# A ring of three 1 MB weight units instead of four in a three-block transformer kernel

**Trace summary.** One profiled execution on the slowest core, in us unless ns is written; L12 is line 12 of the kernel. 1 busy time (PEld: TensorE's weight loads), 2 busy tenths in 40 slices (PEclk: granted clock), 3 DMA queues, 4 the chain that ended last, 5 costly groups with the idle time before them and its releaser, 6 DMA issues.

```text
span 3732.7 us, 53454 instructions
## 1 busy us (share of the span) xinstructions
PE 3539.7 (95%) x22454; PEld 3026.8 (81%) x22454; DVE 2241.4 (60%) x3270; ACT 1582.5 (42%) x2140; POOL 111.7 (3%) x165
## 2 busy tenths in 40 slices
PE   7999989888997998999999999999999999999998
PEld 6877877666886877887888888888877888888887
DVE  5566654555756655655667645665676766546644
ACT  3454332323453344433454434444444444434444
POOL 2000000000011000000010000001100000000000
PEclk8999999999997999999999999999999999999999
DMA  5544422222662554543556656665554456556653
GB/s 176 177 162 135 139 95 96 80 88 94 214 190 82 172 167 124 158 146 115 177 182 183 192 185 187 185 190 190 169 158 148 157 169 192 190 183 186 193 185 125
DMA packets 587353, 591.45 MB, mean 158 GB/s; under 512 B 20887, under 2 KB 581351, under 8 KB 587112
## 3 DMA queue, kind: packets, MB, share of 16 engines
q1 hardware_dynamic: 587112, 588.04, 50.4%
HBM read 581.68 MB, written 6.32 MB: 158 GB/s over the span
## 4 chain that ended last, share of the span: by engine, by line
PE 70%; DVE 8%; ACT 3%; issue 2%; DMA 1%; SPq 0%; POOL 0%; ACTq 0%; DVEq 0%
PE gp L2246 42%; PE gp L2252 22%; PE sidep L1002 2%; DVE w_parts L2176 2%; ACT w_parts L2169 2%; PE sidep L514 1%; DVE stage L1901 0%; DMA high<-bias_rows 0%; PE sidep L1521 0%; PE sidep L1522 0%; DVE x_parts L2041 0%; DVE high L1901 0%; ACT lo_half L1817 0%; PE sidep L1221 0%; DVE stage L1897 0%
## 5 line engine op out<-in xcount | busy, mean ns | idle before, releaser
L2176 DVE TENSOR_TENSOR w_parts<-ring,w_parts 128x1024 fp32r<-128x1024 f32 x1084 | 1331.7, 1237 | 941.0 <-ACT w_parts L2169 939.6
L2169 ACT ACTIVATE w_parts<-ring 128x1024 fp32r<-128x1024 f32 x1084 | 1133.7, 1055 | 1062.1 <-PE gp L2252 954.6
L2246 PE MATMUL gp<-x_parts,w_parts 128*128 128x512 f32 x5856 | 1549.9, 404 | 32.1 <-issue 13.6
L2246 PEld LDWEIGHTS gp<-x_parts,w_parts 128*128 128x128 f32 x5856 | 1067.2, 193 | 235.9 <-issue 29.6
L2252 PEld LDWEIGHTS gp<-x_parts,w_parts 128*128 128x128 f32 x5856 | 802.1, 193 | 63.5 <-DVE w_parts L2176 6.0
L2252 PE MATMUL gp<-x_parts,w_parts 128*128 128x256 f32 x5856 | 843.4, 287 | 3.8 <-DVE w_parts L2176 3.8
L2246 PE MATMUL gp<-ff_parts,w_parts 128*128 128x512 f32 x2816 | 717.3, 396 | 4.7 <-ACT w_parts L2169 4.7
L2246 PEld LDWEIGHTS gp<-ff_parts,w_parts 128*128 128x128 f32 x2816 | 505.5, 188 | 101.7 <-ACT w_parts L2169 5.6
L2252 PEld LDWEIGHTS gp<-ff_parts,w_parts 128*128 128x128 f32 x2816 | 385.6, 188 | 32.0
L2252 PE MATMUL gp<-ff_parts,w_parts 128*128 128x256 f32 x2816 | 395.1, 282 | 0.0
L1817 ACT ACTIVATE lo_half<-gp 128x512 f32<-128x512 f32 x255 | 152.3, 597 | 486.5 <-PE gp L2252 486.5
(11 more groups left out here) (369 smaller groups left out, 1692.8 us busy)
## 6 DMA issues: line engine op xcount, KB each, us to landing
ring<-w_in SPq DMA_DIRECT2D x220, 1024.0 KB, 5.2
ring<-w_ff SPq DMA_DIRECT2D x128, 1024.0 KB, 5.8
ring<-w_up SPq DMA_DIRECT2D x64, 1024.0 KB, 5.8
ring<-w_down SPq DMA_DIRECT2D x64, 1024.0 KB, 5.7
ring<-w_out SPq DMA_DIRECT2D x48, 1024.0 KB, 5.7
ring<-w_branch_rwkv SPq DMA_DIRECT2D x8, 1024.0 KB, 5.5
ring<-w_branch_attn SPq DMA_DIRECT2D x8, 1024.0 KB, 5.7
gate_scratch<-stage SPq DMA_DIRECT2D x16, 256.0 KB, 2.0
```

The lines of the kernel that those rows point to most:

```text
L2169: act.activation(w_parts[:, q % PARTS, 0], ring[:, u % RING, SLOT * (q % 2):SLOT * (q % 2) + SLOT, :], ACT.Copy).then_inc(high_split, 1)
L2176: v.tensor_tensor(w_parts[:, q % PARTS, 1], ring[:, u % RING, SLOT * (q % 2):SLOT * (q % 2) + SLOT, :], w_parts[:, q % PARTS, 0].bitcast(F ...
L2246: pe.matmul(gp[:, k % 2, j, :, :], w_parts[:, q % PARTS, 0, c, j * P:(j + 1) * P], operand(s, b, SLOT * n + c), start=(n == 0 and c == 0), ...
```

**Starting point.**

| what | value |
|---|---|
| time, median of 3 (lowest to highest) | 3726.41 us (3726.21 to 3733.36) |
| the profiled execution, its own time | 3734.39 us |
| its span on the core | 3732.7 us |
| PE (TensorE) busy | 3539.7 us (95%) |
| DVE (VectorE) busy | 2241.4 us (60%) |
| ACT (ScalarE) busy | 1582.5 us (42%) |
| DMA, mean over the span | 158 GB/s, ring and other loads 50.4% of 16 engines |
| chain that ended last | PE 70%, DVE 8%, ACT 3%, issue 2%, DMA 1% |
| reading gates back (16 loads of 256 KB) | 4.9 us from issue to landing, median |

**Task.**

```python
def first_block(...):
    h = _rms_norm(x, pre_norm_g[l])
    proj = h @ w_in[l]                          # 2048 x 12288
    ...
    u_r = y_r @ w_branch_rwkv[l]
    u_a = y_a @ w_branch_attn[l]
    merged = (jax.nn.sigmoid(m_r + b_merge[l, 0]) * u_r
              + jax.nn.sigmoid(m_a + b_merge[l, 1]) * u_a)
    o = merged @ w_out[l]
    x = x + _rms_norm(o, post_norm_g[l])
...
# second and third block, beside their mixers:
    x = x + jnp.einsum('btc,cd->btd', merged, w_out[l])
    ff = jnp.square(jax.nn.relu(jnp.einsum('btd,df->btf', h2, w_ff1[l])))
    x = x + jnp.einsum('btf,fd->btd', ff, w_ff2[l])
```

**Modification.** The ring holds three units, 3 MB, instead of four. Everything in the program that names `RING` follows it: the tile, the number of semaphores, the units loaded at the start, and the wait of a load, which is now for the unit three back instead of four back. In SyncE's loop unit u is now issued at position 2(u-3) and no longer at 2(u-4).

```diff
 UNIT = 8
 SLOT = 4
-RING = 4
+RING = 3
 PARTS = 3
```

**Predicted.** The prediction took TensorE, busy for 95% of the span, to bound the kernel. It added 1.2 us for the branch section to 3726.4 us, giving 3727.6 us, with a range of 3721 to 3738 us.

**Effect.** The kernel needs nearly the same time, 0.14% less.

With three units the kernel took 3724.64 us (median of 20 runs, 3721.18 to 3732.93), the kernel before 3730.44 us in the same comparison (median of 20, 3724.78 to 3739.31). The ratio is 0.9986, with a 95% interval of 0.998 to 0.9992: faster by 0.14%, about 5 us. That is small, but clear of noise, and it is not the way that was forecast.

A forecast was written before the change was run, and what follows sets the result against it.

The forecast's parts named there:

- the start and the other side loads: At the kernel's start and the other side loads, the lost lead seemed to fit into the margin; no time was added.
- The steady stretches: Weight loads at full pace: about 5.5 us of margin stay where 11 us stood, so these stretches keep their time.
- The branch section: At its start the gates are read back before the next unit, so TensorE begins one slot about 1.2 us later.
- The way to slower: More such places pay, each followed by a lower-clock slot: six at 2.8 us give 3743 us; over 0.2% slower 14%.

**Why the prediction was wrong.**

The forecast was a loss of 1.2 us, from 3726.4 to 3727.6 us; measured was a gain of 0.14% (0.08% to 0.20%), about 5 us, from 3730.44 to 3724.64 us. The size was within the 0.2% that had been given 82%, and the time within the range of 3721 to 3738 us, but the direction was wrong, and the gain came from a place to which the prediction had given nothing.

**What made the kernel faster.** At the start SyncE issues the third and, with a ring of four, the fourth weight unit, and only then the LoRA weights, five small loads of 1.5 MB together for two low-rank projections. All of them go through SyncE's one queue. With three units one read of 1 MB less stands ahead of the LoRA loads; VectorE's work on the LoRA weights begins at 31.67 us instead of 34.67, and TensorE, which idled 3.57 us for it, doesn't idle (0.25 us in a second trace). The next slot's high part, which ran at 3.78 us behind the idle time, takes 2.19 us. In sum, the low part of that slot begins at 45.20 us instead of 49.78: 4.6 us. The chip showed that this is the cause. With four units and only the fourth one issued behind the LoRA loads the ratio was 0.9986 (0.9977 to 0.9995), that of the whole change. With three units and a spare 1 MB read in the fourth one's place it was 0.9999 (0.9987 to 1.0011) and, run once more, 0.9995 (0.9983 to 1.0006). With two spare reads it was 1.0004 (0.9995 to 1.0013), and TensorE idled 5.21 us.

**The step that failed.** The prediction said that "the start and the other side loads seem to fit into the margin". Of the start it asked only whether each weight unit would still arrive in time, so it could find a loss there and no gain. The unit taken out of the first issues was wanted late (the copy of its first slot ran at 41.67 us), while the loads behind it were wanted at once. The trace of before had both numbers: VectorE idle 4.87 us until the last LoRA load had landed, and TensorE idle 3.57 us until VectorE was done. This term was left out of the sum; it has 4.6 us, with the sign against the forecast.

**The steady stretches: right.** They were to keep their time with a margin of some 5.5 us between a unit's landing and its copy; the prediction's own terms, 13.9 us of lead less 2.4 us less a landing of 5.6 us, leave 5.9 us. The sections from up2_0 to the last slot, almost half of the kernel, took 1782.1 to 1782.3 us in three traces with four units and 1782.1 to 1782.4 us in four with three. Outside the branch section no copy waited for a load.

**The branch section: right in mechanism, and near in size.** The gates, 4 MB, are read back ahead of the next unit; the copy was to wait until its unit landed and TensorE to begin one slot about 1.2 us late. The copy waited 6.9 us, and TensorE 1.01 us. In the two slots around it the three-unit kernels took 10.2 to 11.7 us in four traces and the four-unit kernels 7.7 to 9.6 us in three, so the whole cost is 0.6 us or more; much of that spread is the clock (the slot's high part took 2.00 us in one four-unit trace and 3.75 us in one three-unit trace).

**The way to slower did not come.** It wanted six such places at 2.8 us each. There was one, and the slot behind it was slow with four units already (3.58 us for its high part, and 3.46 us with three).

**The order of the reads.** The Trainium skill, page "DMA: Bandwidth & Descriptors", section "Queues, rings and completion order", says that each DMA engine takes the descriptors of a ring in ring order. By that a later load is begun behind what was issued before it, although nothing in the program depends on it. The traces agree, with 2.7 to 3.0 us for each 1 MB read put ahead of the LoRA loads, and they show the delay in SyncE's issues: the last LoRA load was issued at 26.24 us with no extra read ahead, at 29.26 and 29.39 us with one and at 32.21 us with two, and VectorE started 5.0 to 5.4 us behind it each time.

**The sum, and what stays open.** 4.6 us from the profiled pair less the 0.6 to 1 us of the branch section is 3.6 to 4.0 us, and the measured ratio stands for 3.0 to 7.5 us. The start's gain isn't one number: its third to seventh slot took 24.6 and 23.5 us in two traces of before, 22.2 us with three units and the spare read, and 19.3 to 20.2 us where no extra unit stood ahead, a gain of 2 to 5 us, mostly by whether the slot behind the idle time gets the full clock. The profiled pair differed by 12.1 us; 9.0 us of that are shorter sections of the second block (index2, v2), in which TensorE had 10.5 and 10.2 us at 1.2 GHz and not 20.4 and 20.5. They do not explain the times: a four-unit kernel with the long ones in its trace had the whole gain, and the three-unit kernel with one spare read had the short ones and no gain that shows. Of four traces with three units three had the short ones (index2 in 52 us) and one the long (55.3 us), of three with four units none had the short ones. Whether these come more often with three units was not settled.

**What to carry to other kernels.**

A prefetch is also something that stands ahead of others in a queue: when its depth changes, look at the first issues of the program and at what is issued right behind them, and ask who waits for that. A load wanted late can be issued behind one wanted now, at any ring depth; here that one move was worth the whole change and needed no smaller ring. And a ring's margin is used up where the issuing engine is held up by other transfers, not in the steady stretch, so count the time there.

**What the runs showed of the hardware.**

With not one instruction changed, two traces of the same kernel differed by 1 to 3 us in six sections, with both signs. Between kernels, sections of 50 to 140 us came out 2.5 to 5 us longer or shorter by how much of them TensorE ran at 1.2 GHz: the row of index2 took 56.5 us with 20.4 us at that clock and 51.9 us with 10.5 us, and in the same 60 us around it the granted clock was 0.72 to 0.80 on average. The Trainium skill, page "TensorE: Matmul & The Clock Gate", section "What's actually happening", says of a kernel's start that the same kernel counts different numbers of slow matmuls from run to run. The traces agree: the high part of the slot behind the LoRA wait, at 45 us, took 3.78 us in one trace of the kernel before and 2.82 us in the other, and 2.20 us in the kernel with the spare read. A difference between two single traces is therefore a place to look, and only the times of many runs, or further traces, tell whether it belongs to the change.
